# Mixture-of-experts layer on one core: the queue's order from position 28 on, and the order of stages at the crowded expert

**Trace summary.** One profiled execution on the slowest core, in us unless ns is written; L12 is line 12 of the kernel. 1 busy time (PEld: TensorE's weight loads), 2 busy tenths in 40 slices (PEclk: granted clock), 3 DMA queues, 4 the chain that ended last, 5 costly groups with the idle time before them and its releaser, 6 DMA issues.

```text
span 1284.4 us, 14227 instructions
## 1 busy us (share of the span) xinstructions
PE 1218.5 (95%) x5860; PEld 579.2 (45%) x5860; DVE 470.3 (37%) x1004; ACT 163.8 (13%) x309; POOL 7.6 (1%) x27
## 2 busy tenths in 40 slices
PE   8999999999999999998999999999999989999996
PEld 6887888874533333333333333333333323333332
DVE  2675787251533222332322222233222332222223
ACT  2232100311201101110000000110101110001002
POOL 2000000000000000000000000000000000000000
PEclk8989989999999999999999999999999999999999
DMA  5323111195999999999999999699999999999990
GB/s 183 131 87 110 67 67 66 66 389 221 399 425 428 429 426 428 428 426 430 426 428 428 427 428 427 277 427 430 426 428 426 428 428 427 427 429 427 429 375 38
DMA packets 45058, 436.39 MB, mean 340 GB/s; under 512 B 6025, under 2 KB 6250, under 8 KB 20378
## 3 DMA queue, kind: packets, MB, share of 16 engines
q1 hardware_dynamic: 44850, 435.31, 81.4%
q10 hardware_dynamic: 136, 0.10, 0.0%
HBM read 434.35 MB, written 1.05 MB: 339 GB/s over the span
## 4 chain that ended last, share of the span: by engine, by line
PE 61%; DMA 34%; DVE 3%; ACT 1%; issue 1%; SPq 0%; DVEq 0%; ACTq 0%
PE psum L709 58%; DMA ring<-in_w_down 34%; PE psum L1035 1%; PE psum L1007 1%; DVE ring L1379 1%; PE psum L1013 0%; DMA acc<-in_x 0%; PE psum L730 0%; DVE ring L1240 0%; ACT ring L508 0%; DVE acc L1640 0%; DVE ring L1236 0%; PE psum L765 0%; DVE ring L1372 0%; DVE ring L1255 0%
## 5 line engine op out<-in xcount | busy, mean ns | idle before, releaser
L709 PE MATMUL psum<-ring,work 128*64 128x512 f32 (+1 forms) x3192 | 702.1, 594 | 40.8 <-DMA ring<-in_w_down 39.8
L709 PEld LDWEIGHTS psum<-ring,work 128*64 128x64 f32 (+1 forms) x3192 | 232.9, 137 | 485.4 <-issue 470.5
L709 PE MATMUL psum<-ring 128*128 128x256 f32 (+7 forms) x1016 | 233.4, 388 | 3.6 <-DVE ring L1372 2.7
L1518 DVE COPY work<-psum 128x512 f32<-128x512 f32 x33 | 22.8, 691 | 502.3 <-PE psum L709 502.3
L709 PEld LDWEIGHTS psum<-ring 128*128 128x128 f32 (+1 forms) x1016 | 183.2, 196 | 48.0 <-issue 17.5
L709 PE MATMUL psum<-work 128*128 128x64 f32 (+4 forms) x928 | 186.7, 474 | 4.0 <-DVE work L1336 2.9
L709 PEld LDWEIGHTS psum<-work 128*128 128x128 f32 (+4 forms) x928 | 79.0, 169 | 67.6 <-issue 60.6
L1545 DVE TENSOR_TENSOR acc<-acc,psum 128x1024 f32<-128x1024 f32 x66 | 77.3, 1212 | 5.0 <-PE psum L709 5.0
L655 ACT ACTIVATE work<-psum 128x512 f32<-128x512 f32 x33 | 19.7, 598 | 375.8 <-PE psum L709 375.8
L1513 DVE TENSOR_TENSOR work<-psum,gain 128x512 f32<-128x512 f32 x34 | 23.5, 692 | 112.4 <-PE psum L1007 112.4
L675 ACT ACTIVATE work<-psum 128x512 f32<-128x512 f32 x33 | 19.7, 597 | 288.6 <-PE psum L709 288.6
(11 more groups left out here) (222 smaller groups left out, 417.3 us busy)
## 6 DMA issues: line engine op xcount, KB each, us to landing
ring<-in_w_gate_up SPq DMA_DIRECT2D x128, 2048.0 KB, 26.4
ring<-in_w_down SPq DMA_DIRECT2D x64, 2048.0 KB, 24.3
ring<-in_w_in SPq DMA_DIRECT2D x6, 2048.0 KB, 8.9
ring<-in_w_merge SPq DMA_DIRECT2D x4, 2048.0 KB, 8.0
ring<-in_w_out SPq DMA_DIRECT2D x2, 2048.0 KB, 10.3
ring<-in_w_conv_out SPq DMA_DIRECT2D x1, 2048.0 KB, 7.7
ring<-in_w_dn_out SPq DMA_DIRECT2D x1, 2048.0 KB, 8.1
acc<-in_x SPq DMA_DIRECT2D x1, 1024.0 KB, 5.5
```

Source lines behind the costliest of these rows:

```text
L709: return nc.tensor.matmul(o, l, r, start=a, stop=z, **kw)
L1518: V.tensor_copy(gu_s[:, 512:1024].rearrange("p (four c) -> p four c", c=P), pb[1].rearrange("p (c four) -> p four c", c=P)).then_inc(S["ev ...
```

**Old kernel.**

- time, median of 3 runs: 1281.31 us (1280.91 to 1283.23)
- the profiled execution: 1286.2 us, span 1284.4 us
- TensorE (PE) busy: 1218.5 us, 95%
- VectorE (DVE) busy: 470.3 us, 37%
- HBM read: 434.35 MB, mean 339 GB/s over the span
- queue for the weights, share of the 16 DMA engines: 81.4%

**Task.**

```python
logits = tokens @ w_router + b_router
top_vals, top_idx = lax.top_k(logits, TOP_K)
gates = jax.nn.softmax(top_vals)
# for each expert e, on the tokens that chose it:
gu = xb @ w_gate_up[e] + b_gate_up[e]           # 1024 -> 2048
gate = jnp.minimum(gu[:, :D_FF], SWIGLU_LIMIT)
up = jnp.clip(gu[:, D_FF:], -SWIGLU_LIMIT, SWIGLU_LIMIT)
act = (up + 1.0) * gate * jax.nn.sigmoid(SWIGLU_ALPHA * gate)
y = act @ w_down[e] + b_down[e]                 # 1024 -> 1024
out[token] += y * gate_of_token
```

**Modification.** The crowded expert moves from position 16 to position 12. At it, TensorE does gate and up of both its blocks before the down stage of the first: block 12's down stage follows block 13's gate and up. In the queue, from position 29 on, the down weights of a position are asked for ahead of the gate and up of the next one (down 28, gate and up 29, down 29, ...), and the same holds for further blocks, of which this input has none. The load of the final gain goes out at position 4 instead of 2.

```diff
-WIDEPOS = E // 2
+WIDEPOS = 12
+DOWN_FIRST = E - 4
...
             for p in range(2, E):
                 at = expert_of(sp, last_block(p))
+                if p > DOWN_FIRST:
+                    next_down(p - 1, before)
                 next_gate_up(p, at)
-                next_down(p - 1, before)
+                if p <= DOWN_FIRST:
+                    next_down(p - 1, before)
                 before = at
-                if p == 2:
+                if p == 4:
                     sp.wait_ge(s_bm, 4)
...
             def further_block(n):
 
+                last_down(n - 1)
                 next_gate_up(position(n), expert_of(sp, n))
-                last_down(n - 1)
...
                 gate_up(MAIN, n, p % 2, xg, 16 * (p // 2 + 1))
+                if n == WIDEPOS + 1:
+                    down(MAIN, n - 1, 16 * (p + 1), lambda: None)
                 if n > 0:
...
                 pe.wait_ge(m_ptc, n + 2)
-                down(MAIN, n, 16 * (p + 1), lambda: turn_gathered(MAIN, n + 1))
+                if n == WIDEPOS:
+                    turn_gathered(MAIN, n + 1)
+                else:
+                    down(MAIN, n, 16 * (p + 1), lambda: turn_gathered(MAIN, n + 1))
```

**Effect.** Run time stayed within half a per cent, down by 0.39%.

| | before | after |
|---|---|---|
| time, median of 20 runs | 1281.97 us (1280.43 to 1286.68) | 1278.30 us (1274.87 to 1281.54) |
| ratio, 95% interval | | 0.9961 [0.9951, 0.9971] |
| profiled execution | 1286.2 us, span 1284.4 us | 1281.4 us, span 1279.6 us |

A forecast was written before the change was run, and what follows sets the result against it. In the last third the expert-weight queue, slower than TensorE, was taken to bound the kernel; 1281.3 - 7.1 (three end blocks) + 0.7 (crowded expert) = 1274.9 us, predicted as 1275 us, between 1270.5 and 1278.5, with chance 0.88 of faster.

The forecast's parts named there:

- three blocks at the end: Blocks 28 to 30: down weights land 6 us or more early, so 26.95 instead of 29.32 us each, 7.1 us off.
- the turn of the order: Queue at position 28: asking for down 28 directly behind down 27 costs it about 2 us, unseen by TensorE.
- one gap of 10.5 us becomes two: Queue at the crowded expert: gaps of 3.2 and 8 us, together 11.2 us, 0.7 us more than before.
- SyncE's two requests: Crowded expert: gate-and-up request at about 817.0, data at 818.7; next down weights' data flow at 846.2.
- position 12 instead of 16 changes nothing: Crowded expert's place: no change in time, as the queue is the slower at position 12 too.
- The step that failed: Final gain's load, position 4 instead of 2: the prediction does not mention it and gives it no term.
- The strongest way to slower: Crowded expert: late first down stage opens second 8 us gap, first stays, end gains nothing: 1289 us; slower overall 0.06.
- both gaps close: Queue at the crowded expert: if both gaps close instead, near 1265 us; no separate chance given.

**Why the time fell by 5 us, and where the forecast stood.**

The change is faster for one reason: at the end the queue brings down weights ahead of the next gate and up, so that blocks 28, 29 and 30 no longer wait for them. From the second half of down 27 to the last down stage's end the kernel took 118.61 us before and 111.22 us after, 7.4 us less. With this part alone it had 111.22 us there too, and its ratio was 0.9945 [0.9926, 0.9964]. The rest of the change gives part of it back: 1.5 us at the crowded expert, where the queue's one gap became two, and about 1.2 us for loading the final gain two positions later. 7.4 - 1.5 - 1.2 = 4.7 us; the profiled spans differ by 4.8 us, the measured ratio 0.9961 is 5.0 us. The medians of the single parts add up to less (0.9945, 1.0022 and 1.0015 multiply to 0.9982), but their intervals are each 0.1 to 0.2% to either side, so the product's is about 0.3%; the stretches of the traces are the finer measure.

Point by point, the forecast being 1275 us (6.4 us less) with a range of 1270.5 to 1278.5, and the time 1278.3 us:

- That three blocks at the end would run at TensorE's own 26.95 us instead of the queue's 29.32, worth 7.1 us, was right: they ran at 26.9 us, and 7.4 us were won. That this is won block by block is shown by turning the queue's order at two other positions: from position 30 on, one block, the last stretch was 2.4 us shorter (ratio 0.9978 [0.9960, 0.9996]); from position 24 on the end was 9.9 us shorter and not 17, for then TensorE waits 6.1 us for the last gate and up weights. With the turn at 28 there are no such waits, so the gain still grows with the number of blocks there.
- That the turn of the order, down 28 asked for directly behind down 27, costs the queue about 2 us which TensorE doesn't see was right in kind, not in size: the queue lost 4.2 us between 1150 and 1165 us (308 GB/s on average, against 428), and TensorE waited for nothing behind it.
- That at the crowded expert one gap of 10.5 us becomes two that add up to a little more was right; the size was off: forecast 3.2 and 8.0 us, measured 4.6 and 7.2. SyncE's two requests went out within 0.4 us of where the forecast put them (29.5 and 56.5 us behind the second half of the down stage ahead of the crowded expert, forecast 29.3 and 56.9). So the size was not missed at the requests but in the queue, which stops and starts slowly: with these edges the old gap is 11.4 us and the two new ones 12.9. Which edge makes the difference stays open. The second gap is set by the second block's down stage, which can't be earlier, as TensorE has two blocks' work to do for one expert's weights. In the stretch until the queue is again what TensorE waits for, the new order took 12.9 to 13.0 us beyond the weights' own time, the old one 11.4 to 12.0. So the term is 1.5 us between the two kernels compared, 0.9 to 1.6 over all executions, and not 0.7.
- That position 12 instead of 16 changes nothing was right within half a microsecond: with it alone the ratio was 1.0007 [0.9992, 1.0022].
- The step that failed was to leave the move of the final gain's load out of the sum, without a word on it. At position 2 its 0.5 MB went through beside a pause of the queue, in the stretch where the queue waits for TensorE; at position 4 they hold up a queue that is full (427 to 428 GB/s from 400 to 580 us before). With this move alone the stretch from the request for gate and up 3 to the second half of down 8 grew from 210.8 to 212.1 us and the ratio was 1.0015 [1.0002, 1.0028]. That all of the 1.2 us is due to the move is not shown: one of six kernels with the load at position 2 had 211.8 us there, the other five 210.6 to 210.9.

These 1.2 us and the 0.8 us at the crowded expert, less the 0.3 us that the end gave more, make up the 1.7 us between the forecast's 6.4 and the 4.7 us that the stretches add up to. The measured 1278.3 us is another 1.7 us further from the forecast's sum, 1274.9: the kernel before had a median of 1282.0 us over 20 runs and not the 1281.3 us over three that the sum starts from, and the medians fell by 3.7 us where the stretches give 4.7. So the time came out only 0.2 us inside the range.

The strongest way to slower that the forecast named, a second gap without the first one closing and no gain at the end (1289 us), did not come: the first gap did shrink, from 10.5 to 4.6 us. Nor did both gaps close, for which it had put 1265 us.

**What to carry to other kernels.**

Where one queue and one engine run nearly level (29.4 against 26.9 us a block), look at what the engine still has to do when the last transfer lands, and order the last few transfers so that the ones it needs first come first; how many blocks ahead to turn the order follows from their difference per block, until another weight binds. Where an engine has more work than the queue has loads (two blocks on one expert's weights), ask of a new order of stages when the last buffer behind the next loads is freed: here the second block's down stage came no earlier, so the gap was only split and cost 0.9 to 1.6 us more. And the place of a small transfer belongs in the sum: 0.5 MB behind a full queue took about 1.2 us more here than beside a pause.

**What the runs showed of the hardware.**

On an idle queue data start in two steps. In the kernel before, the request at the crowded expert went out at 824.31 us; these are the stretches behind it (last column GB/s):

```profile
824.31:825.21 0.90, 0.90 (x6) 0.29 (x4) 0.00 (x0) 0.00 (x0) 0.00 (x0) 1.00 0.00 0
825.21:825.71 0.50, 0.50 (x6) 0.18 (x4) 0.00 (x0) 0.00 (x0) 0.00 (x0) 1.00 2.38 459
825.71:827.00 1.29, 1.29 (x10) 0.43 (x8) 0.00 (x0) 0.00 (x0) 0.00 (x0) 1.00 0.43 140
827.00:829.00 2.00, 2.00 (x12) 0.68 (x10) 0.00 (x0) 0.00 (x0) 0.00 (x0) 1.00 1.03 442
```

The first bytes are counted 0.9 us after the request's start, and the full rate holds only from 827 us, 2.7 us after it. Between the two the queue is slow, so that the whole start costs as much as if data flowed at the full rate from 827 - 2 x 205/428 = 826.0 us, 1.7 us after the request; the forecast reckoned its gaps with this figure. At the two requests of the crowded expert after the change (700.91 and 727.86 us) the first bytes are counted 0.9 us after the request, too. The Trainium skill (DMA: Bandwidth & Descriptors, section "Latency and other measured facts") gives about 0.6 us to the first byte for hardware queues. The trace agrees, if the request's own 0.33 us on SyncE are taken off the 0.9.

In each profiled execution TensorE's granted clock falls one to three times in the expert part for a few microseconds; the wait just before is 2.2 to 3.4 us there, where 1.8 is usual, and TensorE is otherwise busy. A wait of that length didn't always bring one: with the crowded expert's part of the change alone, the clock stayed at 1.00 around a wait of 3.3 us that ended at 966.65 us. After, one of them is this stretch (TensorE's busy us first, then the other engines', PEclk, DMA share, GB/s):

```profile
973.00:979.00 6.00, 4.23 (x12) 1.43 (x14) 0.53 (x1) 0.00 (x0) 0.00 (x0) 0.72 0.98 418
```

and the first half of a down stage in it takes 5.30 us instead of 3.65. A mean of 0.72 between 1.0 and the half level (2.4 and 1.2 GHz) means that about half of these 6 us went at the lower one. As the next request of the queue waits for that half stage, a dip costs about 1.5 us in the part where TensorE waits for the queue: before, two blocks took 60.27 us (1034.07 to 1094.34) instead of 58.72. The profiled executions of before and after had two dips each, so they are not in the difference between these two.
